# Hybrid retention and mixture-of-experts step on one core: output projection as three rounded products, in column halves

### What does this kernel compute?

```python
def token_mixer(x, ...):                       # x: 384 tokens x 1024
    proj = jnp.einsum('bld,de->ble', x, w_in)  # w_in 1024 x 3584
    ...                                        # retention (4 heads of 128), short convolution (512 channels)
    y = jnp.einsum('ble,ed->bld', jnp.concatenate([ret_out, conv_out], axis=-1), w_out)  # w_out 1024 x 1024
    return y, s_ret_new, s_conv_new

def encoder_layer(x, ...):
    m, s_ret_new, s_conv_new = token_mixer(x, ...)
    h = layer_norm(DEEPNORM_ALPHA * x + m, ln1_g, ln1_b)
    f = moe(h, ...)    # top 4 of 32 experts by router logits; expert: 1024 -> 2048, SwiGLU, 1024 -> 1024
    y = layer_norm(DEEPNORM_ALPHA * h + f, ln2_g, ln2_b)
    return y, s_ret_new, s_conv_new
```

### What was edited?

The pieces of w_out become column halves of 512 rows each. ScalarE rounds them to float32r, the first half into rooms 2 and 3, the second into rooms 4 and 5, once the input projection has left these; VectorE (first half) and GpSimd (second half) write the low parts in place. The mixed activations are split in the same way, by ScalarE into the room of x_hi and by VectorE over xt. Each product becomes three: high by high, high by low, low by high. The first column half runs for all tiles chunk by chunk, the second tile by tile. The state updates of the streams come ahead of the first residual, the transposes, logits and ranks of tiles 1 and 2 come after the last product, and SyncE fetches the expert pieces for rooms 2 to 5 later.

```diff
+HIGH_ROOMS = ((2, 3), (4, 5))
...
         with ExitStack() as early:
             w_parts = sb("w_parts", [128, PARTS, 2, PW // 2], F32R, early)
+        with ExitStack() as early:
+            out_parts = sb("out_parts", [128, RING, PW], F32R, early)
         ring = sb("ring", [128, RING, PW])
...
+        with ExitStack() as early:
+            mixed_lo = sb("mixed_lo", [128, 2 * H, T], F32R, early)
         qkt = sb("qkt", [128, 2 * H, T], ctx=mix)
         qo = sb("qo", [128, NT, DR], ctx=mix)
...
+        mixed_hi = x_hi
...
             return ring[:, n, :] if n < RING else old_rooms[:, n - RING, :]
 
+        def out_words(n, c):
+
+            return mixer_room(IN_PIECES + 2 * n + c // 4), slice((c % 4) * 512, (c % 4 + 1) * 512)
+
+        def out_hi(n, c):
+
+            return out_parts[:, HIGH_ROOMS[n][c // 4], (c % 4) * 512:(c % 4 + 1) * 512]
+
+        def out_lo(n, c):
+            r, o = out_words(n, c)
+            return out_parts[:, r, o]
+
...
             def out_piece(i):
-                k = (i - IN_PIECES) * 256
-                return room(mixer_room(i)).rearrange("p (k n) -> p k n", n=D), \
-                    w_out[k:k + 256, :].rearrange("(k p) n -> p k n", p=128)
+                c, k = (i - IN_PIECES) // 2 * 512, (i - IN_PIECES) % 2 * 512
+                return room(mixer_room(i)).rearrange("p (k n) -> p k n", n=512), \
+                    w_out[k:k + 512, c:c + 512].rearrange("(k p) n -> p k n", p=128)
 
...
+            high_rooms = HIGH_ROOMS[0] + HIGH_ROOMS[1]
             for n in range(PARTS, free):
-                sp.wait_ge(piece_used, MIX_PIECES - RING + n + 1)
-                first_room(n)
+                if n not in high_rooms:
+                    sp.wait_ge(piece_used, MIX_PIECES - RING + n + 1)
+                    first_room(n)
...
             first_room(RING + 1)
+            sp.wait_ge(piece_used, IN_PIECES + 2)
+            for n in HIGH_ROOMS[0] + (free, free + 1):
+                first_room(n)
             sp.wait_ge(rets_stored[1], 16)
             sp.wait_ge(rets_stored[2], 16)
             first_room(RING + 2)
@@ -517,15 +542,14 @@
             sp.wait_ge(retp_stored, 16)
             first_room(RING + 3)
             first_side(LATE[1])
-            for n in range(free, RING):
-                sp.wait_ge(piece_used, MIX_PIECES - RING + n + 1)
+            sp.wait_ge(piece_used, MIX_PIECES)
+            for n in HIGH_ROOMS[1] + (free + 2, free + 3):
                 first_room(n)
-            sp.wait_ge(piece_used, MIX_PIECES)
+            sp.wait_ge(h_ready, 2 * NT)
+            for j in LATE[2:]:
+                first_side(j)
             sp.wait_ge(logit_mm, NT)
             for j in EARLY:
-                first_side(j)
-            sp.wait_ge(h_ready, 2 * NT)
-            for j in LATE[2:]:
                 first_side(j)
             for g in range(WIDE, FIRST_FILLS):
...
-            for h, b in enumerate((0, 1, 2, 7)):
+            for h, b in enumerate((0, 7, 2, 1)):
                 for t in range(NT):
                     mm = pe.transpose(bank[b][:, t * 128:(t + 1) * 128], qo[:, t, h * 128:(h + 1) * 128], ident)
                 mm.then_inc(o_t, 1)
...
+            mix_banks = ((0, 1), (7, 3), (2, 4))
             tr_banks = (0, 1)
 
-            def wout(t, n, between={}, chunks=range(KC)):
-                for c in chunks:
-                    if (t, n) == (0, 0) and c < H:
-                        pe.wait_ge(o_t_out, c + 1)
-                    if (t, n, c) == (0, 0, H):
-                        pe.wait_ge(conv_ready, CT)
+            def out_high(c):
+
+                pe.wait_ge(mixed_hi_ready, c + 1)
+                for t in range(NT):
+                    if c == 0:
+                        pe.wait_ge(o_t_out, t + 1)
+                    out, x = bank[mix_banks[t][0]][:, :], mixed_hi[:, c, t * 128:(t + 1) * 128]
+                    pe.matmul(out, x, out_hi(0, c), start=(c == 0), stop=False)
+                    pe.matmul(out, x, out_lo(0, c), start=False, stop=False)
+
+            def out_low(c):
+
+                pe.wait_ge(mixed_lo_ready, c + 1)
+                for t in range(NT):
+                    mm = pe.matmul(bank[mix_banks[t][0]][:, :], mixed_lo[:, c, t * 128:(t + 1) * 128], out_hi(0, c),
+                                   start=False, stop=(c == KC - 1))
+                    if c >= KC - 2 and t == NT - 1:
+                        mm.then_inc(piece_used, 1)
+                    elif c == KC - 1:
+                        mm.then_inc(mix_low_mm, 1)
+
+            def wout(t, between={}):
+
+                for c in range(KC):
                     if c in between:
                         between[c]()
-                    w = room(mixer_room(IN_PIECES + c // 2)).rearrange("p (k n) -> p k n", n=D)
-                    mm = pe.matmul(bank[mix_banks[t][n]][:, :], qkt[:, c, t * 128:(t + 1) * 128],
-                                   w[:, c % 2, n * 512:(n + 1) * 512], start=(c == 0), stop=(c == KC - 1))
-                    if (t, n) == (NT - 1, 1) and c % 2 == 1:
+                    x_h, x_l = mixed_hi[:, c, t * 128:(t + 1) * 128], mixed_lo[:, c, t * 128:(t + 1) * 128]
+                    out = bank[mix_banks[t][1]][:, :]
+                    pe.matmul(out, x_h, out_hi(1, c), start=(c == 0), stop=False)
+                    pe.matmul(out, x_h, out_lo(1, c), start=False, stop=False)
+                    mm = pe.matmul(out, x_l, out_hi(1, c), start=False, stop=(c == KC - 1))
+                    if t == NT - 1 and c >= KC - 2:
                         mm.then_inc(piece_used, 1)
-                if (t, n) != (NT - 1, 1) and KC - 1 in chunks:
+                if t < NT - 1:
                     mm.then_inc(mix_mm, 1)
 
...
             def logits(t):
-                if t < NT - 1:
-                    pe.wait_ge(h_t_out, 2 * (t + 1))
-                else:
-                    pe.wait_ge(h_t_out, 2 * t + 1)
-                    pe.wait_ge(h_t_out_v, 1)
                 for c in range(KC):
+                    if c % 4 == 0:
+                        pe.wait_ge(h_t_out, 2 * t + c // 4 + 1)
                     mm = pe.matmul(bank[5][:, t * E:(t + 1) * E], xt[:, c, t * 128:(t + 1) * 128], wr[:, c, :],
                                    start=(c == 0), stop=(c == KC - 1))
                 mm.then_inc(logit_mm, 1)
...
-            wout(0, 0, chunks=range(H))
-            wout(0, 1, chunks=range(H))
-            wout(0, 0, chunks=range(H, KC))
+            pe.wait_ge(out_hi_ready, KC)
+            pe.wait_ge(out_lo_ready[0], KC)
+            for c in range(H):
+                out_high(c)
+            pe.wait_ge(conv_ready, CT)
             streams(0)
-            wout(0, 1, chunks=range(H, KC))
+            for c in range(H, H + 2):
+                out_high(c)
             streams(1)
-            wout(1, 0)
+            for c in range(H + 2, KC):
+                out_high(c)
             streams(2)
-            wout(1, 1, {4: lambda: streams(3)})
+            for c in range(H):
+                out_low(c)
+            streams(3)
+            for c in range(H, KC):
+                out_low(c)
+            pe.wait_ge(out_hi_ready, 2 * KC)
+            pe.wait_ge(out_lo_ready[1], KC)
+            wout(0)
+            pe.wait_ge(sts_out, H)
+            wout(1)
             pe.wait_ge(router_in, 32)
-            transpose_h(0)
-            pe.wait_ge(sts_out, H)
-            wout(2, 0)
-            logits(0)
+            wout(2, {2: lambda: transpose_h(0), 6: lambda: logits(0)})
             transpose_h(1)
-            wout(2, 1, {2: lambda: logits(1), 6: early_ranks})
+            logits(1)
+            transpose_h(2)
+            early_ranks()
+            logits(2)
             pe.wait_ge(first_slots, 1)
             gather_first(0, range(KC))
             gather_first(1, range(5))
-            transpose_h(2)
-            gather_first(1, range(5, 7))
-            logits(2)
-            gather_first(1, range(7, KC))
+            pe.wait_ge(mask_ready, 3)
+            ranks(2)
+            gather_first(1, range(5, KC))
             pe.wait_ge(sel_ready, 1)
             gate_up_bias(0)
-            pe.wait_ge(mask_ready, 3)
-            ranks(2)
             pe.wait_ge(first_slots, 2)
             gather_first(2, range(KC))
...
-            high_parts(*range(21, 26))
+            def out_high_parts(n, chunks):
+
+                for c in chunks:
+                    if c % 4 == 0:
+                        mixer_wait(act, IN_PIECES + 2 * n + c // 4)
+                    r, o = out_words(n, c)
+                    act.copy(out_hi(n, c), room(r)[:, o]).then_inc(out_hi_ready, 1)
+
+            high_parts(21)
+            act.wait_ge(piece_used, 10)
+            out_high_parts(0, range(4))
+            high_parts(22)
+            out_high_parts(0, range(4, KC))
+            high_parts(23, 24, 25)
+            act.wait_ge(piece_used, 12)
+            out_high_parts(1, range(KC))
...
             act.wait_ge(piece_used, IN_PIECES)
```

(85 more changed lines are left out.)

### Where does the old version spend its time?

How to read it: one execution, slowest core, us unless ns; L and a number is a source line. 1 busy time by engine, 2 the same in 40 slices (tenths; PEclk the granted TensorE clock), 3 DMA queues, 4 the chain that set the end, 5 groups by cost and what they waited for, 6 DMA issues and landing times.

```text
span 1131.2 us, 13406 instructions
## 1 busy us (share of the span) xinstructions
PE 1084.0 (96%) x5494; PEld 534.8 (47%) x5494; DVE 314.1 (28%) x574; ACT 180.7 (16%) x310; POOL 89.4 (8%) x48
## 2 busy tenths in 40 slices
PE   8999999999999999999999999989898989898994
PEld 5889945535444343434343434343434343343431
DVE  3584955321212213030303120303030302112114
ACT  3242101111111111111111201111111111111101
POOL 4675400000000000000000000000000000000002
PEclk9999999899999999999999999999999999999998
DMA  9963387899999999999999999999999999999993
GB/s 353 335 214 112 127 320 268 347 399 408 424 426 428 426 428 426 427 430 426 427 428 429 430 427 428 429 431 427 428 427 430 429 427 428 429 429 426 428 427 135
DMA packets 52640, 436.23 MB, mean 386 GB/s; under 512 B 5952, under 2 KB 15936, under 8 KB 25888
## 3 DMA queue, kind: packets, MB, share of 16 engines
q1 hardware_dynamic: 46080, 428.67, 91.5%
q10 hardware_dynamic: 6528, 7.09, 1.8%
HBM read 431.78 MB, written 3.97 MB: 385 GB/s over the span
## 4 chain that ended last, share of the span: by engine, by line
PE 65%; DMA 25%; DVE 1%; POOL 0%; issue 0%; ACT 0%; DVEq 0%; SPq 0%; POOLq 0%
PE bank L906 25%; DMA ring<-w_down 21%; PE bank L932 17%; PE bank L842 8%; PE bank L582 4%; DMA old_rooms<-w_down 3%; PE bank L712 2%; DMA xy<-x_tok 1%; PE bank L958 1%; PE bank L887 1%; PE bank L960 1%; PE bank L767 1%; PE bank L915 1%; PE bank L737 0%; PE bank L851 0%; PE bank L854 0%
## 5 line engine op out<-in xcount | busy, mean ns | idle before, releaser
L906 PE MATMUL bank<-ring,xg 128*64 128x512 f32 x1536 | 345.2, 595 | 7.2 <-DMA ring<-w_gu 7.1
L906 PEld LDWEIGHTS bank<-ring,xg 128*64 128x64 f32 x1536 | 105.4, 136 | 209.4 <-issue 187.6
L932 PE MATMUL bank<-ring,act_t 128*64 128x512 f32 x672 | 150.7, 594 | 7.0 <-DMA ring<-w_down 7.0
L906 PE MATMUL bank<-old_rooms,xg 128*64 128x512 f32 x496 | 112.4, 595 | 5.0 <-DMA old_rooms<-w_gu 5.0
L1558 DVE SCALAR_TENSOR_TENSOR oo_lo<-oo_raw,gate_s,oo_hi 128x512 fp32r<-128x512 f32 x32 | 24.0, 751 | 311.3 <-ACT oo_hi L1133 311.3
L1585 DVE TENSOR_SCALAR gate_c<-bank 128x512 f32<-128x512 f32 x32 | 22.1, 692 | 264.2 <-PE bank L906 264.2
L842 PEld LDWEIGHTS bank<-onehot,hid 128*128 128x128 f32 x720 | 85.9, 196 | 12.2 <-issue 12.2
L932 PEld LDWEIGHTS bank<-ring,act_t 128*64 128x64 f32 x672 | 46.2, 136 | 90.7 <-issue 78.3
L842 PE MATMUL bank<-onehot,hid 128*128 128x128 f32 x720 | 88.8, 283 | 0.0
L1571 DVE TENSOR_TENSOR xy<-xy,bank 128x512 f32<-128x512 f32 x84 | 52.7, 682 | 107.7 <-PE bank L960 107.7
L1210 POOL TENSOR_TENSOR rstd<-veps,minus_half 128x1 f32<-128x1 f32 x6 | 3.3, 546 | 980.1 <-DVE veps L1379 980.1
(11 more groups left out here) (211 smaller groups left out, 869.8 us busy)
## 6 DMA issues: line engine op xcount, KB each, us to landing
ring<-w_gu SPq DMA_DIRECT2D x90, 2048.0 KB, 30.5
ring<-w_down SPq DMA_DIRECT2D x41, 2048.0 KB, 33.0
old_rooms<-w_gu SPq DMA_DIRECT2D x30, 2048.0 KB, 30.6
old_rooms<-w_down SPq DMA_DIRECT2D x13, 2048.0 KB, 32.9
ring<-w_in SPq DMA_DIRECT2D x13, 1024.0 KB, 14.5
ring<-w_gu SPq DMA_DIRECT2D x12, 1024.0 KB, 5.7
old_rooms<-w_down SPq DMA_DIRECT2D x6, 1024.0 KB, 10.1
over_q<-w_down SPq DMA_DIRECT2D x3, 2048.0 KB, 17.3
```

What stands on the lines that cost most here:

```text
L906: mm = pe.matmul(bank[2 * a + n][64 * hf:64 * hf + 64, :], xg[:, c, 64 * a:64 * a + 64], w[:, col:col + 512], start=False, stop=(c == KC - 1))
L932: mm = pe.matmul(bank[b][64 * hf:64 * hf + 64, :], act_t[:, a, c % 4, 64 * (c // 4):64 * (c // 4) + 64], w[:, c % run, hf * 512:(hf + 1) * ...
```

### What were the times without the change?

| | |
|---|---|
| median of 3 runs | 1130.44 us (1130.36 to 1130.7) |
| profiled execution | 1133.25 us, its span 1131.2 us |
| TensorE busy | 1084.0 us (96%) |
| weight loads of TensorE | 534.8 us (47%) |
| VectorE, ScalarE, GpSimd busy | 314.1, 180.7, 89.4 us |
| moved | 436.23 MB, mean 386 GB/s |
| chain that ended last | TensorE 65%, DMA 25%; L712 (output projection) 2%, L906 and L932 (experts) 42% |
| output projection, L712 | 96 records, from 141.44 to 193.4 us, other products between |
| granted clock from 200 to 210 us | 0.66; 1.00 in every ten us from 60 to 200 us |

### What happened to the run time?

The kernel needs nearly the same time, 0.37% less.

The changed kernel takes 1126.6 us (median of 7 executions, 1124.78 to 1127.85) against 1130.44 us (7 executions, 1129.76 to 1131.23). The ratio is 0.9963, 95% interval 0.9954 to 0.9972: faster by 3.8 us, where 10.4 us were forecast and the range began at 4.9 us. The profiled execution took 1127.85 us, the slowest of the seven, with a span of 1125.9 us. Its mean granted clock was also the lowest of the seven, 0.987. Three others with 0.988 to 0.989 took 1126.6 to 1127.38 us, and three with 0.991 to 0.992 took 1124.78 to 1126.28 us, so what follows is read in one of the slower executions.

What follows compares the result with a forecast made beforehand. It took TensorE as the path up to the experts, which then run at the speed their weights arrive. Terms 10.4 + 1.2 - 0.7 - 0.4 = 10.5 us took 1130.4 to about 1120 us, range 1116 to 1125.5.

Steps and rivals of the forecast that it cites:

- the cost of the tail: After the last projection product: more transposes, logits and ranks left, mostly filling waits for VectorE; cost 0 to 2 us.
- the case in which the experts wait for weights: Delayed pieces queue behind stores: 10 us lost, low clock 2 to 3 us more, 1133 us; slower given 0.04.
- the main term: Output projection on TensorE: 48 full-precision products, 42.8 us, become 144 rounded ones, 32.4 us; removes 10.4 us.
- the splits of the weights lie in idle time: Splits other than the first rounding copy use idle ScalarE and VectorE near 100 to 110 us, GpSimd from 146 us.
- the 1.17 us that the new order had removed: TensorE's wait behind the late x_tok transfer, expected to go because state updates no longer stand behind it.
- The rounding copy ahead of the first product: One rounding copy must finish before the first projection product; a cost of about 0.7 us.
- the four delayed pieces: Expert pieces for four rooms, some 4 x 2.46 us of transfer, move into 160 to 195 us and barely fit.
- start and end of the experts move together: First expert product (209.18 us) and landing of pieces issued from 201.71 us (about 211 us) shift together; that is the gain.

### Why was the prediction wrong?

The direction was right (faster, 1126.6 us, ratio 0.9963 with an interval of 0.9954 to 0.9972), the size was not: 1120 us was forecast, and 1126.6 lies beyond the upper end, 1125.5 us.

**Main cause.** TensorE's clock was at half speed for most of the stretch between the output projection and the experts, and that took back about half of what the change would have won: counted from the head transposes, the first expert product came 4.3 us earlier than before, and 9.4 us earlier once the clock was held. The granted clock was 0.50 (1.2 GHz of 2.4) from 186.4 to 200 us; in the kernel before it was so for about 7 us, in the last part of that stretch. The way from the last projection product to the first expert product grew from 15.91 to 21.62 us. With two unused products in the 1.54 us in which TensorE waits there for a layer norm, the clock stayed at 1.00, the way took 16.58 us, and the kernel 1121.93 us. The same two products placed among the projection products, where TensorE was busy, gave 1128.27 us. So 21.62 - 16.58 = 5.0 us of the changed kernel belong to the clock, and the two runs differ by 6.3 us for the same added work.

**The step that failed** was first the cost of the tail. The forecast said that after the last product more transposes, logits and ranks are left than before, that most of it fills waits for VectorE, put this at 0 to 2 us, and counted 0.4 us in its sum. The tail grew by 5.7 us. Of that, 3.3 us is work that had only moved there from between the projection products, so the net cost was 2.4 us. Without the 5.0 us of the low clock it would have been a gain of 2.6 us. The waits of the tail shrank only from 3.1 to 2.2 us, so they took up less of the moved work than the forecast held; but this alone costs nothing, as the same work is missing ahead. What cost was the clock, which the forecast left out of this term. It knew the low clock of the kernel before (0.66 from 200 to 210 us) and used that only for the case in which the experts wait for weights. It should have asked for every stretch that was moved what it is made of. Before, wide projection products of 512 columns stood between the transposes and logits of tile 1; afterwards those of tiles 1 and 2 and the first ranks follow each other, products of 32 and 128 columns, with waits of 0.24, 1.54 and 0.43 us. The runs show that filling one of these waits with wide products holds the clock; whether the wait or the narrow products around it let it fall, no run separates. The Trainium skill, "TensorE: Matmul & The Clock Gate", section "What's actually happening", names two states of the clock, 1.2 and 2.4 GHz; the trace agrees, with 0.50 and 1.00 in stretches of 2 us, and values between only where a stretch holds a change.

**The second step that failed** was the size of the main term. Forecast: 48 full-precision products at 0.89 us become 144 rounded ones at 0.225 us, 10.4 us less. Measured, from start to start of the products without waits and without the other work between them: 42.3 to 34.7 us, 7.7 us less. The rounded products start 0.229 us apart in an unbroken run (163.08 to 163.31 us), which makes 33.0 us for 144; the other 1.7 us are larger gaps at the first products and wherever transposes, logits or state updates stand between, which the price per product left out. That the way from the head transposes to the end of the projection shrank by 10.05 us (53.28 to 43.23) looks like the forecast's 10.9 us for products and waits, but it contains the 3.3 us of moved work.

**The wait that came instead.** The forecast held that the splits of the weights lie in idle time. For ScalarE and the first half of VectorE this held. GpSimd's half, from 145.5 us on, fell on VectorE's split of the activations: four of those took 5.62 us instead of 1.96 us. The state update behind them came late, and TensorE waited 1.42 us, more than the 1.17 us that the new order had removed. The rounding copy ahead of the first product cost a wait of 0.63 us, near the 0.7 us forecast. So the waits inside the projection grew by 0.9 us where 0.5 us less was forecast. With GpSimd held back until VectorE was done, the projection took 1.49 us less and the kernel 1125.6 us, a gain of 1.0 us that is not clear of the noise. The Trainium skill, "SBUF — State Buffer", section "SBUF: two separate sides", tells of a port pair that VectorE (with two operands in SBUF) and GpSimd lock against each other for a whole instruction. The trace agrees so far as both engines were slower together than apart, 5.62 and 12.90 us against 1.96 and 10.03 us.

**The sum, term by term**, from the head transposes to the first expert product, in the profiled executions (the medians differ by 3.8 us):

| | forecast | measured |
|---|---|---|
| projection products | -10.4 us | -7.7 us |
| waits inside the projection, rounding copy included | -0.5 us | +0.9 us |
| tail, less what moved there | +0.4 us | +2.4 us |
| sum | -10.5 us | -4.3 us |

All three terms missed to the same side. With the wait filled the kernel took 1121.93 us, inside the forecast's range, and that is in part luck: products and waits were still 4.1 us short, and a tail 3.0 us better than forecast made up for most of it. Some 2 us of these come from the old tail, which had run in part at the low clock itself. This is an estimate: its last 16 gather records took 3.45 us against 2.05 us at 1.00, and from the ranks of the last tile to these gathers it took 2.18 us, against 1.54 us at the full clock when that kernel's own wait was filled.

**Transfers.** The forecast said that the four delayed pieces still fit, and that start and end of the experts move together. Both held. The first expert product waited for no transfer; in the profiled executions it came 5.30 us earlier and the span was 5.3 us shorter. With the wait filled the start came another 4.5 us earlier (203.88 to 199.39 us) and the median was 4.7 us less.

### What carries over to other kernels?

A product removed from TensorE is worth its time only if the clock holds in what is left: list the waits and the narrow products that stand together after the change (no run here separates the two), and read the granted clock there in windows of 2 us, in the old and the new trace. Where a wait for another engine cannot be removed, a few unused wide products inside it can be worth more than they cost (two of 0.89 us bought 4.7 us here); the control is the same products where the engine is busy. When work is moved across a boundary at which you measure, count it on both sides: a part that got shorter may only have handed its work on. When work is moved to GpSimd "in idle time", look at what VectorE does in that time, and order the one that TensorE waits for first.

### What did the runs show of the hardware?

- The low clock outlasts the wait in which it fell. It fell inside a wait of 1.54 us and stayed at 0.50 until 200 us, though TensorE was busy for 10.00 of the 10 us from 190 us on, with products of 32 and 128 columns only.
- It differs between executions of one kernel. The changed kernel had mean clocks of 0.987 to 0.992 in seven executions, with the two unused products in the wait 0.995 in all four.
- How much a fill buys is not proportional to it. In the kernel before, three products in a wait of 1.25 us moved the fall of the clock by about 2 us, halved the low stretch (6.8 to 3.4 us) and moved the time by nothing (1130.67 against 1130.61 us).
- An edit that saves time ahead of such a stretch can lose it inside: with the projection finished 1.5 us sooner and the wait filled, the clock of the profiled execution fell at a later wait of 1.15 us, and the time was 1122.82 us, no better than the 1121.93 us without that edit.
- VectorE and GpSimd slow each other: 12.90 + 5.62 us together, 10.03 + 1.96 us apart.
- The first twelve records of TensorE (six products) took 7.18 to 8.43 us in seven profiled executions, and all that follows shifts with them; a difference of 1 us between two profiled starts is therefore no finding.
